# Transform, key, query and value units in a new order, mixed tiles split inside their stream, merge sums shared with GpSimd

**Trace summary.** How to read it: one execution, slowest core, us unless ns; L and a number is a source line. 1 busy time by engine, 2 the same in 40 slices (tenths; PEclk the granted TensorE clock), 3 DMA queues, 4 the chain that set the end, 5 groups by cost and what they waited for, 6 DMA issues and landing times.

```text
span 2985.9 us, 59702 instructions
## 1 busy us (share of the span) xinstructions
PE 2891.6 (97%) x23648; PEld 2785.5 (93%) x23648; DVE 2051.6 (69%) x3323; ACT 1368.7 (46%) x2212; POOL 154.7 (5%) x222
## 2 busy tenths in 40 slices
PE   8999999999999999999999999999999999899998
PEld 8889999888999999998889999999999999779998
DVE  4658786658778778768764476867758667776655
ACT  5555445555546432354544354222542235555544
POOL 0000000000000001110000020000201002000000
PEclk9999999999999999999999999999999999999999
DMA  6436765435666666551212354545655445226464
GB/s 238 144 113 197 230 240 166 149 103 180 226 211 201 210 206 207 172 185 58 81 43 91 104 185 160 210 151 175 205 167 203 147 146 186 75 78 193 157 192 146
DMA packets 148053, 487.54 MB, mean 163 GB/s; under 512 B 16400, under 2 KB 25872, under 8 KB 147728
## 3 DMA queue, kind: packets, MB, share of 16 engines
q1 hardware_dynamic: 126688, 407.22, 41.7%
q0 software_dynamic: 21168, 77.60, 7.7%
HBM read 482.66 MB, written 1.05 MB: 162 GB/s over the span
## 4 chain that ended last, share of the span: by engine, by line
PE 86%; DVE 8%; ACT 3%; issue 1%; DMA 1%; POOL 0%; SPq 0%; ACTq 0%; DVEq 0%; POOLq 0%
PE bank L2065 24%; PE bank L2066 23%; PE bank L2067 23%; DVE wlo L1156 3%; PE bank L1983 2%; PE bank L1984 2%; PE bank L1985 2%; ACT whi L621 2%; DVE acc L1765 2%; PE aux L2292 1%; PE bank L2310 1%; DMA raw<-in_w_stream 1%; PE bank L2143 1%; PE aux L2299 1%; PE bank L2085 0%
## 5 line engine op out<-in xcount | busy, mean ns | idle before, releaser
L2065 PE MATMUL bank<-uhi,whi 128*128 128x256 f32 x4968 | 1395.4, 281 | 5.4 <-ACT vc L824 3.5
L2067 PE MATMUL bank<-uhi,wlo 128*128 128x256 f32 x4968 | 1379.7, 278 | 0.0
L2066 PE MATMUL bank<-ulo,whi 128*128 128x256 f32 x4968 | 1379.7, 278 | 0.0
L1156 DVE TENSOR_TENSOR wlo<-raw,whi 128x1024 fp32r<-128x1024 f32 (+4 forms) x850 | 950.8, 1120 | 370.2 <-ACT whi L621 362.5
L2065 PEld LDWEIGHTS bank<-uhi,whi 128*128 128x128 f32 x4968 | 934.8, 188 | 23.1 <-issue 18.4
L621 ACT CAST whi<-raw 128x1024 fp32r<-128x1024 f32 (+4 forms) x850 | 811.8, 961 | 286.6 <-PE bank L2067 186.3
L2066 PEld LDWEIGHTS bank<-ulo,whi 128*128 128x128 f32 x4968 | 934.0, 188 | 3.4 <-issue 3.1
L2067 PEld LDWEIGHTS bank<-uhi,wlo 128*128 128x128 f32 x4968 | 936.1, 188 | 0.0
L2065 PE MATMUL bank<-yhi,whi 128*128 128x256 f32 x1740 | 493.9, 284 | 15.6 <-DVE wlo L1156 7.9
L2066 PE MATMUL bank<-ylo,whi 128*128 128x256 f32 x1764 | 491.2, 278 | 0.0
L2067 PE MATMUL bank<-yhi,wlo 128*128 128x256 f32 x1740 | 484.5, 278 | 0.0
(11 more groups left out here) (299 smaller groups left out, 2939.6 us busy)
## 6 DMA issues: line engine op xcount, KB each, us to landing
raw<-in_w_stream SPq DMA_DIRECT2D x674, 512.0 KB, 3.8
big<-in_w_ada POOLq DMA_DIRECT2D x64, 512.0 KB, 3.9
vt<-in_w_ada POOLq DMA_DIRECT2D x51, 512.0 KB, 3.8
raw<-in_w_stream SPq DMA_DIRECT2D x80, 256.0 KB, 2.7
raw<-in_w_stream SPq DMA_DIRECT2D x48, 384.0 KB, 3.0
bbb<-in_w_ada POOLq DMA_DIRECT2D x29, 512.0 KB, 5.2
raw<-in_w_stream SPq DMA_DIRECT2D x32, 192.0 KB, 2.4
raw<-in_w_stream SPq DMA_DIRECT2D x16, 128.0 KB, 2.0
```

Of the source, the lines that this page charges most:

```text
L1156: ve.tensor_tensor(wlo[:, u % SLOTS, 0:n], raw[:, u % SLOTS, 0:n], whi[:, u % SLOTS, 0:n].bitcast(F32), ALU.subtract).then_inc(s_low, 1)
L2065: te.matmul(out_, whi[:, u % SLOTS, w], hi(k)[:, cols], start=k == 0, stop=False)
L2066: te.matmul(out_, whi[:, u % SLOTS, w], lo(k)[:, cols], start=False, stop=False)
L2067: ins = te.matmul(out_, wlo[:, u % SLOTS, w], hi(k)[:, cols], start=False, stop=k == plan.kt[u] - 1)
```

**Old kernel.**

| | before |
|---|---|
| time, median of 3 runs | 2986.7 us (2983.54 to 2991.34) |
| time of the profiled execution | 2987.72 us |
| its span | 2985.9 us |
| TensorE busy (matmuls) | 2891.6 us, 97% |
| TensorE weight loads | 2785.5 us, 93% |
| VectorE busy | 2051.6 us, 69% |
| ScalarE busy | 1368.7 us, 46% |
| GpSimd busy | 154.7 us, 5% |
| granted TensorE clock, mean | 0.987 |
| HBM read | 482.66 MB |

**Reference program.**

```python
# first block, in each of two layers
merged = (jax.nn.sigmoid(g_a) * (y_a @ w_br_a)
          + jax.nn.sigmoid(g_b) * (y_b @ w_br_b)
          + jax.nn.sigmoid(g_c) * (y_c @ w_br_c))
return merged @ w_out

# second block: the mixer, in each of two layers; h are the 256 latent tokens, hc the 256 context tokens
u = ada_norm(h, g_mix[l], sh2, sc2)
z_conv, z_cq, z_ckv, z_kr, z_four = split_mixing(u @ w_in[l])
k_lat, v_lat = mla_kv(z_ckv, z_kr, g_kvnorm[l], w_ukv[l], cos, sin)
k_ctx, v_ctx = mla_kv(zc_ckv, zc_kr, g_kvnorm[l], w_ukv[l], None, None)
q_lat = mla_q(z_cq, g_qnorm[l], w_uq[l], cos, sin)
attn = attend_blocked(q_lat, jnp.concatenate([k_ctx, k_lat], axis=1),
                      jnp.concatenate([v_ctx, v_lat], axis=1))
y = merge_branches(u, conv_module(z_conv, ...), attn @ w_o_mla[l], fourier_mix(z_four, ...), w_bgate[l], b_bgate[l], w_out[l])
h = h + gt2 * y
# the same for hc, in the first of the two layers only

# merge_branches: g = sigmoid(u @ w_bg + b_bg), (g0 * y_conv + g1 * y_mla + g2 * y_four) @ w_out
# conv_module: a depthwise convolution of 31 taps over 384 channels, then a layer norm and a product
# fourier_mix: a Fourier transform over the 128 channels of each of 4 groups and over the tokens, then a product
```

**Change tried.**

- The stage `kv` of eight units and the stage `q` of eight become four: keys in the order 2, 3, 0, 1 (`kvk`), first queries (`qa`), values (`kvv`), the other queries (`qb`). Key units stand ahead of the token step of Fourier steps 0, 1 and the last; the fourth key unit behind them; then the first queries; then two value units, the first two score products, and the other two value units. ScalarE and VectorE follow that order, with the subtraction of a transformed tile ahead of the taps of its step.
- The portions of taps change: none at two positions of the input units, 5 or 3 instead of 6 or 3 in a Fourier step, and fewer behind the key units.
- The mixed tiles go to tiles of their own (`sent`), and each is split one tile after its sum, inside the stream of gates. The output projections take all but the last k-tile without a wait (late 8 becomes 1).
- In the first block's merge, GpSimd adds the first two branches, and VectorE the third; the split of a merged tile comes one unit later. Rows of `lg` alternate in groups of four.
- In the half-norm helpers a shift on ScalarE is issued one unit later than before.
- The GpSimd ring for the modulation weights of `fup200` waits for the last tile of `bout0`, and its sums of squares come first.

```diff
@@ -121,6 +126,11 @@
             order += [(name + "c", every), (name, every)]
         elif name == "fdown112":
             order += [(name, every), (name + "c", every)]
+        elif name[:2] == "kv":
+            keys_, values = [every[j] for j in KEYS], every[4:]
+        elif name in ("q0", "q1"):
+            l, n = name[1], FIRST_QUERIES[int(name[1])]
+            order += [("kvk" + l, keys_), ("qa" + l, every[:n]), ("kvv" + l, values), ("qb" + l, every[n:])]
         elif name[:3] == "mix":
             order.append((name, [every[j] for j, _ in MIX[int(name[3])]]))
         elif name == "fup100":
@@ -207,7 +217,7 @@
             first = self.per * (m + 1)
             self.places[2 * m] = first
             self.places[2 * m + 1] = min(first + self.per // 2, self.steps)
-        self.first = 2 if l < L - 1 else 4
+        self.first = FIRST_QUERIES[l]
         self.queries = {j: (j - self.first) // 2 for j in range(self.first, H)}
 
     def at(self, n):
...
+                (over("sent_hi", BIG2 + 4, [P, 4, T2], F32R), over("sent_lo", BIG2 + 8, [P, 4, T2], F32R))]
+
+        def mixed(m, part):
+            return sent[m // 4][part][:, m % 4, :]
+
         spare = over("spare", YLO + 8, [P, T2], F32)
 
         swaps = [over("swapped_hi", YHI, [P, 2, T2], F32), over("swapped_lo", YLO, [P, 2, T2], F32)]
-        swapped = [t[HD:QK, b, :] for t in swaps for b in range(2)]
+        swapped = [[pp[HD:QK, 2 + b, :] for b in range(FIRST_QUERIES[l] // 2)] +
+                   [t[HD:QK, b, :] for t in swaps for b in range(2)] for l in range(L)]
         dft = pp[:, 0:3, :].rearrange("p a b -> p (a b)")
         xsum = pt1[:, 1, 0:S]
...
         ring = lambda name: ring2 if name[0] == "f" else ring1
         block = ctx.enter_context(nc.Block())
+
+        def query_unit(l, j):
+            n = FIRST_QUERIES[l]
+            return U[f"qa{l}"] + j if j < n else U[f"qb{l}"] + j - n
+
+        def keys_at(n):
+
+            return {0: 0, 1: 1, n - 1: 2}
 
         def after(u):
 
...
-            free = {"up00": ("merge0", 23), "up10": ("merge1", 23), "fup200": ("bout0c", 0)}
+            free = {"up00": ("merge0", 23), "up10": ("merge1", 23), "fup200": ("bout0", DT - 1)}
             rotations = {"fup102": 0, "fup112": 1}
...
@@ -553,9 +579,22 @@
                     else:
                         ins.then_inc(s_hsum, 1)
 
+            def merge_pairs(l):
+
+                for m in range(DT):
+                    at = MERGE_ROWS * (m % 2)
+                    pool.wait_ge(*after(U[f"merge{l}"] + 3 * m))
+                    pool.wait_ge(*after(U[f"merge{l}"] + 3 * m + 1))
+                    nc.gpsimd.tensor_tensor(lg[:, at, :], lg[:, at, :], lg[:, at + 1, :], ALU.add).then_inc(s_paired, 1)
+
             pool.wait_ge(s_used, SLOTS)
             pool.dma_start(cs[:, :, :], c_d.rearrange("p (s d) -> p s d", s=2)).then_inc(s_c, 16)
             for name, (first, per, _, _) in plan.ada.items():
+                if name in ("up00", "up10"):
+                    merge_pairs(int(name[2]))
+                if name == "fup200":
+                    for s in seams[name]:
+                        add_squares(s)
                 if name in free:
                     stage, j = free[name]
                     pool.wait_ge(*after(U[stage] + j))
@@ -596,11 +635,11 @@
                             load(r, i)
                 if name == "up02":
                     add_squares1()
-                for s in seams.get(name, ()):
+                for s in seams.get(name, ()) if name != "fup200" else ():
                     add_squares(s)
                 if name in rotations:
...
@@ -779,6 +818,18 @@
                 cols = slice(s * S, (s + 1) * S)
                 sc.activation(uhi[:, m, cols], big1[:, m, cols], ACT.Identity,
                               bias=mods(l, 3 * which)[:, m, s:s + 1]).then_inc(s_hhigh, 1)
+
+            def late_shifts(l, which, s, tiles):
+
+                waiting = []
+
+                def then(j):
+                    while waiting:
+                        half_shift(l, which, s, waiting.pop(0))
+                    waiting.extend(tiles.get(j, ()))
+                    while DT - 1 in waiting:
+                        half_shift(l, which, s, waiting.pop(0))
+                return then
 
             def to_second(j):
 
...
@@ -847,19 +898,24 @@
                 for br in range(3):
                     gate_rows(0, br)
 
-                def evac_m(j, i):
-                    if j % 3 == 2:
-                        val.wait(1)
-                        sc.copy(x1hi[:, 4 * i + j // 3, :], lg[:, 3 + (j // 3) % 2, :]).then_inc(s_ahi, 1)
-                    if j in (4, 7, 10) and isinstance(i, int) and i == 0:
+                def merged(m):
+                    val.wait(1)
+                    sc.copy(x1hi[:, m, :], lg[:, MERGE_ROWS * (m % 2) + 3, :]).then_inc(s_ahi, 1)
+
+                def evac_m(j):
+                    if j % 3 == 0 and j:
+                        merged(j // 3 - 1)
+                    if j in (4, 7, 10):
                         gate_rows(1, (j - 4) // 3)
+                    if j == 23:
+                        merged(DT - 1)
                 um = U[f"merge{l}"]
                 for j in range(24):
                     if j < 23:
                         high(um + j + AHEAD + (j > 20))
                     if j == 20:
                         high(um + 21 + AHEAD)
-                    evac_m(j % 12, j // 12)
+                    evac_m(j)
                 norm1(f"out{l}", p1("ln1_g", l, DT), p1("ln1_b", l, DT))
                 for c, n in enumerate(CHUNKS):
...
@@ -958,10 +1014,22 @@
 
             def query(l, j, from_):
 
-                c0, u0 = S if l == L - 1 else 0, U[f"q{l}"]
-                done(u0, j, 0, 0)
+                c0, u = S if l == L - 1 else 0, query_unit(l, j)
+                done(u, 0, 0, 0)
                 sc.copy(big1[0:QK, j, c0:T2], from_[0:QK, c0:T2])
-                sc.copy(swapped[j // 2][:, j % 2 * S:(j % 2 + 1) * S], from_[QK:P, S:T2]).then_inc(read(u0, j), 1)
+                sc.copy(swapped[l][j // 2][:, j % 2 * S:(j % 2 + 1) * S], from_[QK:P, S:T2]).then_inc(read(u, 0), 1)
+
+            def values(l, first):
+
+                u0 = U[f"kvv{l}"]
+                for j in range(first, first + 2):
+                    high(u0 + j + AHEAD)
+                    done(u0, j, 0, 0)
+                    if j == 1:
+                        act.wait_ge(s_kcopy, 16 * (l + 1))
+                    t = 2 * (j % 2)
+                    sc.copy(vt[:, t:t + 2, first * P:(first + 2) * P],
+                            bank(u0, j)[:, :].rearrange("p (t c) -> p t c", t=2)).then_inc(read(u0, j), 1)
 
             def attention2(l):
                 c0 = S if l == L - 1 else 0
@@ -990,14 +1058,16 @@
                         sc.activation(big1[:, m, c0:T2], pair(u4, k)[:, c0:T2], ACT.Tanh, bias=half_bias[:, m:m + 1],
                                       scale=0.5).then_inc(read(u4, k), 1)
 
+                values(l, 0)
                 exp(0)
                 exp(1)
+                values(l, 2)
                 for n in range(N + 1):
                     if n < N:
                         turned2(n)
                     for j in heads.queries_at(n - 1):
-                        query(l, j, pair(U[f"q{l}"], j))
-                        high(U[f"q{l}"] + j + AHEAD)
+                        query(l, j, pair(query_unit(l, j), 0))
+                        high(query_unit(l, j) + AHEAD)
                     for k in heads.units_at(n - 1):
                         gate4(k)
...
@@ -1085,34 +1155,35 @@
 
 
                 N = FG * (2 - c0 // S)
-                for n in range(N + 1):
-                    if n < N:
-                        stat.wait(1)
-                        sc.copy(big1[:, 2 + n % 2, :], banks[4 + n % 2][:, :]).then_inc(s_aop, 1)
-                    if n:
-                        g, s = (n - 1) % FG, (n - 1) // FG + c0 // S
-                        head.wait(1)
-                        sc.copy(yhi[:, 4 + g, s * S:(s + 1) * S],
-                                banks[6 + (n - 1) % 2][:, 0:S]).then_inc(s_ahi, 1)
-
-
-                u0 = U[f"kv{l}"]
-                for j in range(8):
-                    high(u0 + j + AHEAD)
-                    done(u0, j, 0, 0)
-                    if j < 4:
-                        sc.copy(big2[0:HD, 2 * j, :], bank(u0, j)[0:HD, :])
-                        sc.copy(big2[0:HD, 2 * j + 1, :], bank(u0, j)[HD:P, :]).then_inc(read(u0, j), 1)
-                    else:
-                        t, at = 2 * (j % 2), (j - j % 2 - 4) * P
-                        if j == 5:
-                            act.wait_ge(s_kcopy, 16 * (l + 1))
-                        sc.copy(vt[:, t:t + 2, at:at + 2 * P],
-                                bank(u0, j)[:, :].rearrange("p (t c) -> p t c", t=2)).then_inc(read(u0, j), 1)
+                u0 = U[f"kvk{l}"]
+
+                def channels(n):
+                    stat.wait(1)
```

(202 more changed lines are left out.)

10 lines of the change are left out of this document (6 added, 4 removed).

**Forecast.** TensorE was taken to bound the kernel nearly everywhere, so only its idle and reduced-clock stretches could be won. 17 + 6 + 3 - 5 = 21 us off 2986.7 gave 2965.7, say 2966 us, range 2956 to 2979.

**Effect.** Change in run time: -1.2%.

The kernel takes 2948.94 us (median of 4 runs, 2943.13 to 2951.23) against 2985.12 us on the same chips (2976.81 to 2991.34): a ratio of 0.9876, 95% interval 0.9854 to 0.9898, so 37 us faster. The forecast was 2966 us with a range of 2956 to 2979: the direction held, the size did not.

A forecast was written before the change was run, and what follows sets the result against it.

The forecast's parts named there:

- 17 us from the reordered mixer: Between mixer token transforms and first attention steps, both layers: ready matmuls fill TensorE's gaps, with clock gain, 17 us won.
- 5 for moved taps and queries: Loss set against the gains: 4 us for convolution taps moved into layer 1's attention steps, 1 us for first queries.
- 6 from the early split of the mixed tiles: Both output projections start on seven ready tiles; of their waits of 3.7 and 3.5 us, 6 us come back.
- 2 from the merges: One merge addition on GpSimd and casts one unit later, where TensorE lacks 3.6 of 35 us: 2 us, both layers.
- 1 from the later shifts: ScalarE shifts issued later: 1 us won, no place or wait named.
- 5 and 8 for the gaps: Before the first attention step: about 5 of 7.9 us back in layer 0, about 8 of 11.1 in layer 1.
- 4 more for the clock: Behind the mixer gaps: granted clock means of 0.85 and 0.88 cost at most 9 us together; 4 us back.
- the charge: Layer 1, nine attention steps before the norm: 16 more taps, 6.7 us more for VectorE, charged at 4 us.
- The rival that would have ended at 2981 us: All moved taps on the path (7 us), 13 of 17 us stay as waits: gain 6 us; within 0.3%, chance 0.16.
- the forecast's own 1 us for the first queries: Loss of 1 us charged for the swapped half of the first queries.

**Why the prediction was right in direction and short in size.**

The forecast was 21 us off 2986.7, from four terms: 17 us from the reordered mixer less 5 for moved taps and queries, 6 from the early split of the mixed tiles, 2 from the merges, 1 from the later shifts. The measured gain is 37 us (ratio 0.9876, 0.9854 to 0.9898). The steps missed in both directions. The four parts of the change, each made alone on the kernel before, gained 16 (the later shifts), 7 (the early split), 6 (the merges) and 5 us (the new order) by their ratios, 34 of the 37; the last two do not exclude zero.

**The main cause of the gain is the later shift on ScalarE, which the forecast put at 1 us, without a wait that it named for it.** This is the step that failed. With the later shifts alone the kernel took 2974.3 us against 2990.1, 16 us less (ratio 0.9946, 0.9917 to 0.9975, that is 7 to 25 us), and the four stretches of seams (a seam is where one stage ends and the next begins) that it shortens lost 16.6 us in its trace. ScalarE at the seam into the second feed-forward network, before (start us, us, what):

```profile
1800.04 0.51 ACT L780 ACTIVATE uhi<-big,mod 128x256 fp32r<-128x256 f32 x1 [1.72 <-DVE big L1499]
1800.45 1.03 ACT L621 CAST whi<-raw 128x1024 fp32r<-128x1024 f32 x1
...
1803.17 0.51 ACT L780 ACTIVATE uhi<-big,mod 128x256 fp32r<-128x256 f32 x1 [1.40 <-DVE big L1499]
1803.58 1.03 ACT L621 CAST whi<-raw 128x1024 fp32r<-128x1024 f32 x1
```

and VectorE there:

```profile
1798.05 1.23 DVE L1156 TENSOR_TENSOR wlo<-raw,whi 128x1024 fp32r<-128x1024 f32 x1 [0.79 <-ACT whi L621]
...
1799.53 0.47 DVE L1499 SCALAR_TENSOR_TENSOR big<-h,scl,aux 128x256 f32<-128x256 f32 x1
...
1801.51 1.23 DVE L1156 TENSOR_TENSOR wlo<-raw,whi 128x1024 fp32r<-128x1024 f32 x1 [1.12 <-ACT whi L621]
1802.65 0.48 DVE L1499 SCALAR_TENSOR_TENSOR big<-h,scl,aux 128x256 f32<-128x256 f32 x1
...
1804.64 1.22 DVE L1156 TENSOR_TENSOR wlo<-raw,whi 128x1024 fp32r<-128x1024 f32 x1 [0.79 <-ACT whi L621]
```

It is a ring. The shift (L780) waits for VectorE's product of the same tile (L1499); the cast of the next weight stands behind it; VectorE's subtraction waits for the cast, and the product of the next tile stands behind the subtraction. A turn takes 3.1 to 3.5 us (1798.05, 1801.51 and 1804.64 are starts of subtractions), while TensorE needs 24 matmuls of 113 ns, 2.7 us, for a unit. Neither engine is full, and TensorE still falls behind: at this seam it waits 2.2 us for the low part of a weight:

```profile
1802.95 0.36 PE L1983 MATMUL bank<-uhi,whi 128*128 128x256 f32 x1 [2.24 <-DVE wlo L1156]
```

With the shift one unit later:

```profile
1777.46 0.50 ACT L819 ACTIVATE uhi<-big,mod 128x256 fp32r<-128x256 f32 x1
1777.86 1.04 ACT L660 CAST whi<-raw 128x1024 fp32r<-128x1024 f32 x1
```

```profile
1774.53 0.42 DVE L1424 TENSOR_TENSOR pp<-pp,bank 128x256 f32<-128x256 f32 x1 [0.83 <-PE bank L2163]
...
1777.13 1.22 DVE L1233 TENSOR_TENSOR wlo<-raw,whi 128x1024 fp32r<-128x1024 f32 x1
1778.27 0.47 DVE L1576 SCALAR_TENSOR_TENSOR big<-h,scl,aux 128x256 f32<-128x256 f32 x1
```

no wait stands in front of the shift or the subtraction here, and VectorE waits for TensorE instead (0.83 us for L2163). The opening table of the Trainium skill's page "TensorE: Matmul & The Clock Gate" calls the queues of ScalarE and VectorE strict FIFOs of 8; the trace agrees on the order, as each cast starts 0.41 us behind the start of the shift ahead of it, however long that shift had waited (1.72 and 1.40 us). The row that said it was in the view of TensorE's waits before the change, 10.3 us in 8 waits for a weight's low part at the seams; the forecast did not use it, nor ask what stood in the queue ahead of that subtraction. With the later shifts alone 1.1 us of these were left. In the four stretches 8.2 us of waits went, and a half clock of 3.4 us at 1804, worth 1.7. The other 6.7 of the 16.6 us are matmuls at 113.3 instead of 117.8 ns, and this part may be luck: in 690 matmuls around the second wait at the seams into `fup110` the plain ones came at 117.8 ns in the trace before and in that of the early split alone, but at 113.3 in those of the merge part alone and of the new order alone, which had waits there too, and at 113.3 in all four traces with the later shift. So the ring is shown for some 10 us, and for the rest of the timed 16 it stays open how much is its own.

**The early split of the mixed tiles: 6 us forecast, 10 to 12 in the traces.** The forecast counted the two waits ahead of the output projections, and the mechanism was right; the term left out what stood behind them. The waits of 3.7 and 3.5 us went as forecast, but the stretch into the first output projection lost 6.3 us with this part alone and with the whole change alike, since a half clock of 3.4 us behind the wait went too (1.7 us) and the matmuls behind it came a little closer together. The timed gain of this part alone is 7 us (ratio 0.9976, 0.9954 to 0.9999), which the 6 of the forecast fit as well.

**The merges: 2 us forecast, 7 to 8 in the traces of the whole change.** With the merge part alone they lost 3.4 and 3.2 us, and waits of plain units for a weight fell from 10.0 to 4.4 us; timed, 0.998 (0.9955 to 1.0005), which does not exclude zero. The forecast looked at 190 to 225 us (3.6 us idle), which ends in the middle of the first merge. In the two merges the plain units waited 6.7 us for a weight, 2.4 of it in that window; with the merge part alone 0.5 us of it was left.

**The reordered mixer: 12 us forecast net, 2 to 7 measured.** The filling of gaps worked, but at 10 to 13 us and not 17: 5.2 us in the first layer, 4.8 and 7.2 in the second in two traces of the whole change, 4.6 and 8.6 with the new order alone, which by its time gained 5 us (ratio 0.9983, 0.9963 to 1.0003). The forecast had 5 and 8 for the gaps, which came out in the main, and 4 more for the clock, which did not. The other step that failed is the charge. It was put at 4 us for 16 convolution taps moved into attention steps; the 240 matmuls of those steps took 48.6 us instead of 42.6. This stretch before the change and after it (columns: us; busy us and instructions of PE, PEld, DVE, ACT, POOL; granted clock; DMA share, GB/s):

```profile
2619.60:2662.20 42.60, 35.69 (x242) 28.71 (x242) 34.07 (x80) 16.86 (x37) 0.00 (x0) 1.00 0.27 85
```

```profile
2581.20:2629.80 48.60, 40.18 (x243) 31.44 (x241) 39.99 (x95) 16.90 (x37) 0.00 (x0) 0.89 0.23 74
```

VectorE's 34.07 us busy became 39.99, with 42 taps instead of 28 (14 of 0.42 us are 5.9), and the stretch grew by the same 6.0. VectorE was busy only 80% of the time, 82% after, and yet the pace was its own, as the taps stand between one softmax step and the next, in a chain that TensorE and ScalarE wait on:

```profile
2592.40 0.69 DVE L1233 TENSOR_TENSOR wlo<-raw,whi 128x512 fp32r<-128x512 f32 x1 [1.35 <-ACT whi L660]
2593.01 2.46 DVE L1848 SCALAR_TENSOR_TENSOR acc<-vpad,par,acc 128x256 f32<-128x256 f32 x6
2595.39 0.15 DVE L1883 RECIPROCAL small<-small 128x1 f32<-128x1 f32 x1
2595.57 0.48 DVE L1884 TENSOR_SCALAR pp<-pp,small 128x512 f32<-128x512 f32 x1
```

Six taps, 2.46 us, stand ahead of the scaling that TensorE's transpose waits for. With 28 taps there again, by other portions ahead of the stretch, and all else of the change kept, the stretch took 42.6 us again and its clock was 1.00. The half clock of 10.2 us in it was not what set its length: with the new order alone it was 6.8 us, and the stretch took 48.6 us all the same. This is the cause of the loss in layer 1, shown. That the kernel as a whole gains by the taps put back is not shown: it took 2948.3 us against 2944.0 of the whole change, with intervals that overlap. The 0.4 to 1.7 us lost in the attention of layer 0 was not isolated; TensorE's waits there rose by 0.5 us.

**The clock.** The forecast took 4 us from it in the mixer: with the gaps filled, the granted clock behind them was to stay up. TensorE ran 68 us at half clock before (the last, idle microseconds left out) and 58 us after, 5 us of work in all, but not there. In the first mixer it was 10 us before and 7 and 3 in two traces after; in the second it was 14 us before, 24 and 17 after, and 14 with the taps put back. Together that is 24 us before and 31 and 20 after, so at a microsecond in two it cost 3 us in one trace and gave back 2 in the other.

The rival that would have ended at 2981 us, all taps on the path and the mixer's waits only shifted, was half right for the second layer: its net was +1.2 us in one trace and -1.3 in another. It lost because the gain came from elsewhere. Its sum leaves out the forecast's own 1 us for the first queries; with it the gain is 5 us and the time 2982.

**What to carry to other kernels.**

When two engines feed each other through in-order queues, look for a ring: an instruction that waits for the other engine, with the next weight's cast behind it. Issue it one step later, and both queues run free; that was worth 16 us of 37 here by the times, some 10 of them seen as waits and half clock, though neither of the two engines was full. Work moved into a stage as filler has to be priced by what stands behind it in the queue, not by the engine's busy share: 14 taps of 0.42 us cost 6 us in a stretch where VectorE was 80% busy. And a wait of TensorE is worth more than its length when a half clock follows it: 3.7 us of wait took 1.7 us of half clock along.

**What the runs showed of the hardware.**

TensorE has two paces for the same stream of weight loads and matmuls of 128 by 256 at a granted clock of 1.00 (2.4 GHz): 113.3 and 117.8 ns from one matmul to the next, in stretches of up to 180 us. Matmuls that began 116 to 119 ns after the one before add up to 832 us of the trace before, 696 and 648 us of two traces of the same changed program, and 1008 us of the trace of the reordering alone. In long streams untouched by the change it differed between two executions of one program: matmuls 9000 to 10000 took 113.5 and 117.8 us, matmuls 2300 to 3500 took 141.3 and 136.1. A hundred microseconds more of it cost 4 us, so it blurs comparisons of single traces by some microseconds, and may be part of why 28 runs of the kernel before ranged from 2978 to 3005 us; what sets it stays open. Waits have a part in it but do not decide it. In matmuls 16900 to 17770 the four traces without a wait ran their plain matmuls at 113.3 ns throughout; the four with waits of 1.2 us and of 1.6 to 2.5 us came to the first at 113.3, and behind it two went on at 117.8 and two at 113.3. The Trainium skill, "TensorE: Matmul & The Clock Gate", section "Back-to-back issue gap", has the pace in a stream set by weight load and matmul together, and an isolated gap of N/2.4 + 2.5 ns, by an estimate 109.2 ns for 256 columns. Both paces here lie above that estimate, and the measurement decides.
